# Routing from the unnormalised sum, the first expert's rows gathered by a product, and the first weight buffers moved: one change to a hybrid decoder layer

## The chip, the cores and the metric

The kernel runs on one core of a Trainium2 chip. The core has five engines with queues of their own: TensorE (PE, matrix products; its weight loads are shown apart as PEld), VectorE (DVE), ScalarE (ACT), GpSimd (POOL) and SyncE (SP, which only issues DMAs here). They meet through semaphores. The metric is the device time of one execution in microseconds (us), the median of three runs.

## The reference

One decoder layer over 512 tokens of width 1024, all in float32. Two token mixers read one input projection and are merged by sigmoid gates; then come an output projection, a residual sum with layer norm, a router and a mixture of 16 experts, and a second layer norm. What matters for the change stands from the first norm on:

```python
x = layer_norm(DN_ALPHA * x + merged @ w_out[l], ln1_g[l], ln1_b[l])
moe = grouped_moe(x, w_router, b_router, w_exp_gate[l], w_exp_up[l], w_exp_down[l])
x = layer_norm(DN_ALPHA * x + moe, ln2_g[l], ln2_b[l])

def layer_norm(x, g, b):
    return (x - mu) * rsqrt(var + LN_EPS) * g + b

def shared_group_router(xt, w_router, b_router):
    logits = xt @ w_router + b_router
    # softmax, the group of 4 experts with the best two, the best two experts in it

def grouped_moe(...):
    for e in range(N_EXPERTS):
        h = silu(xt @ w_gate[e]) * (xt @ w_up[e])
        out = out + gates[:, e:e + 1] * (h @ w_down[e])
```

A token goes to two experts. The kernel computes an expert only for the rows that chose it, so it has to route first, and then to collect each expert's rows.

## The kernel before

Every large product is split into three: each operand x is written as hi + lo, with hi a rounded copy that TensorE reads at its full rate, and a product is hi·hi + lo·hi + hi·lo. ACT writes the hi part, DVE the lo part (the difference). For the weights of an expert these two steps are `e_round` (ACT, L1037) and `e_rest` (DVE, L1356).

**Up to the first norm.** The input projection, the two mixers and the branch products run tile by tile (`tile`, L618 to L621; 24 products of 512 columns each for a depth of 1024). The tiles of the gate g_a (counted from `N_GA`) are followed by those of g_r (`N_GR`) and by the second branch's product (`N_BR`). `out_tile(h, t)` (L689) is the output projection for token tile t (128 tokens) and column half h. DVE adds the residual and takes the moments (`residual`), normalises and applies g and b (`norm`, L1365 to L1378), and writes the result x1 in place.

**Routing.** PE transposes each normalised tile (`x1_back`, L713), ACT copies it out (`x1_copy`), PE forms the 16 logits per token (`router`, L726). DVE then works through some 25 small operations (L1460 to L1480): the best experts, the positions of the tokens in each expert's list (a product with a triangular 0/1 matrix, L757 to L761), and for experts 0, 1 and 2 a 0/1 matrix `chosen_by` of list slots against tokens (`listed`). A product of it with the token numbers gives these experts' row lists (`pick_ps`, L815; read by `picked`). POOL gathers their rows with indirect DMAs from `x1d`, a copy of x1 in device memory that SP has stored. The lists of the other experts go through a table in device memory (`tab`, 8 scatters, then read back as `lists`).

**Experts.** Expert b has six weight pieces of 1 MB, here called (b, s): s = 0, 1 gate, s = 2, 3 up, s = 4, 5 down. Each s has one landing buffer `est[s]`, one `ehi[s]` and one `elo[s]`. A landing buffer is free for the next expert's piece when `e_rest` of the piece in it is done (`gu_lo` counts these for s < 4, `d_lo` for s = 4, 5); SP waits for that before it issues the load (`load_expert`, L327 to L344). SP takes its list strictly in order: ... (0, 0), (0, 1), (0, 4), (0, 5), (0, 2), (0, 3), (1, 0), (1, 1), then eight stores of x1 to `x1d`, then (1, 2) to (1, 5), (2, 0) to (2, 3), and from expert 3 on each time (b, 0) to (b, 3), (b - 1, 4), (b - 1, 5). The wait of one load therefore holds back all that stand behind it.

On PE an expert is `rows_t` (8 transposes of its 128 gathered rows), `gate_up` (48 products), `hidden_t` (4 transposes) and `down` (24 products); `down(b - 1)` runs after `gate_up(b)`. Every engine's order around the first experts is written out by hand; from expert 1 or 2 on a loop body `turn` repeats. Products named `warm` fill PE's waits in the routing stage; nothing reads them.

## Time and profile before

| what | value |
|---|---|
| median of three runs (lowest, highest) | 868.54 us (867.75, 870.2) |
| the profiled execution's own time | 869.28 us |
| its span, first to last instruction | 867.6 us |
| PE busy / weight loads / DVE / ACT / POOL | 97% / 79% / 65% / 52% / 8% |
| moved by DMA over the span | 172.14 MB, mean 198 GB/s |
| expert weight loads | 96 of 1 MB, 12.9 to 13.9 us each from issue to landing (median) |
| chain that ended last, by engine | PE 63%, DMA 18%, DVE 12%, ACT 4%, issue 2% |

The profile is one execution. A busy PE includes the `warm` products and says little of whether PE is the limit. The page's slices show two parts: up to about 455 us the DMA moves some 80 to 140 GB/s, and from about 555 us to 800 us it moves 365 to 390 GB/s in every slice. In between lie the output projection, the first norm, the routing and the start of the experts, with DMA rates from 98 to 280 GB/s. The chain that ended last lists, in order of time, what each step had to wait for; in the last part it names PE, DMA, ACT and DVE in turn.

### The profile page before, as it was taken

The numbers are of one execution on the slowest core, as the hardware profiler recorded it, in microseconds if no ns is written. First come the engines' busy times: TensorE is split into PE (matmuls) and PEld (weight loads), VectorE is DVE, ScalarE is ACT, GpSimd is POOL, SyncE is SP. The second block draws the span as 40 slices with busy tenths as digits, with TensorE's granted clock in tenths as the row PEclk, the third lists the DMA queues.
The fourth block names the chain that finished last, engine by engine and source line by source line (L and its number), as shares of the span: only waits on it lengthen the run. The fifth ranks groups of instructions, "written<-read, shape, count | busy, mean of one in ns | idle before, by whom it ended". The sixth has DMA issues, their size and how long they took to land.

```text
span 867.6 us, 11074 instructions
## 1 busy us (share of the span) xinstructions
PE 839.5 (97%) x3810; PEld 688.0 (79%) x3810; DVE 566.9 (65%) x621; ACT 453.4 (52%) x455; POOL 72.4 (8%) x61
## 2 busy tenths in 40 slices
PE   9999999999999999999999998899999999999993
PEld 8788788888888888888888887688888888888751
DVE  4887444444449874423455846699888888889607
ACT  4555434434666653323334142497878777878610
POOL 1000000000000000000000005221122111220100
PEclk9999999999999999999999978999999999999997
DMA  7242324323233333335327653899999999999552
GB/s 202 83 115 80 97 81 138 97 78 116 79 94 102 92 113 96 96 96 178 107 85 276 260 194 98 280 365 389 372 369 366 375 371 378 365 376 370 190 222 97
DMA packets 147346, 172.14 MB, mean 198 GB/s; under 512 B 7554, under 2 KB 90123, under 8 KB 147318
## 3 DMA queue, kind: packets, MB, share of 16 engines
q1 hardware_dynamic: 142214, 161.88, 55.0%
q0 software_dynamic: 5104, 9.90, 3.2%
q8 instruction: 16, 0.26, 0.1%
q14 instruction: 12, 0.10, 0.0%
HBM read 163.99 MB, written 15.24 MB: 207 GB/s over the span
## 4 chain that ended last, share of the span: by engine, by line
PE 63%; DMA 18%; DVE 12%; ACT 4%; issue 2%; SPq 0%; DVEq 0%; ACTq 0%; POOL 0%; POOLq 0%
DMA est<-in_w_exp_gate_dram 18%; PE psA L613 7%; PE psA L614 7%; PE psA L615 7%; DVE elo L1356 6%; PE psB L614 5%; PE psB L615 5%; PE psB L613 5%; ACT ehi L1037 3%; PE psD L613 2%; PE psD L614 2%; PE psD L615 2%; PE psC L614 1%; PE psC L615 1%; PE psC L613 1%
## 5 line engine op out<-in xcount | busy, mean ns | idle before, releaser
L1356 DVE TENSOR_TENSOR elo<-est,ehi 128x2048 fp32r<-128x2048 f32 x96 | 218.5, 2289 | 49.2 <-ACT ehi L1037 49.0
L1037 ACT ACTIVATE ehi<-est 128x2048 fp32r<-128x2048 f32 x96 | 183.1, 1917 | 72.2 <-DMA est<-in_w_exp_gate_dram 25.0
L1157 DVE TENSOR_TENSOR wlo<-wst,whi 128x1024 fp32r<-128x1024 f32 (+1 forms) x76 | 95.0, 1250 | 91.5 <-ACT whi L877 90.4
L877 ACT ACTIVATE whi<-wst 128x1024 fp32r<-128x1024 f32 (+1 forms) x76 | 81.8, 1077 | 71.6 <-PE psB L615 30.6
L784 PE MATMUL psA<-ehi,xe_hi 128*128 128x512 f32 x256 | 101.8, 398 | 2.8 <-DVE xe_lo L1553 2.8
L785 PE MATMUL psA<-elo,xe_hi 128*128 128x512 f32 x256 | 100.3, 392 | 0.0
L786 PE MATMUL psA<-ehi,xe_lo 128*128 128x512 f32 x256 | 100.2, 392 | 0.0
L613 PE MATMUL psB<-xT_hi,whi 128*128 128x512 f32 x208 | 80.9, 389 | 0.0
L614 PE MATMUL psB<-xT_lo,whi 128*128 128x512 f32 x208 | 80.9, 389 | 0.0
L615 PE MATMUL psB<-xT_hi,wlo 128*128 128x512 f32 x208 | 80.9, 389 | 0.0
L784 PEld LDWEIGHTS psA<-ehi,xe_hi 128*128 128x128 f32 x256 | 48.4, 189 | 14.4 <-DVE xe_lo L1553 2.9
L786 PEld LDWEIGHTS psA<-ehi,xe_lo 128*128 128x128 f32 x256 | 48.3, 189 | 10.3
L785 PEld LDWEIGHTS psA<-elo,xe_hi 128*128 128x128 f32 x256 | 48.4, 189 | 9.6
L613 PE MATMUL psA<-xT_hi,whi 128*128 128x512 f32 (+1 forms) x144 | 55.3, 384 | 0.1
L614 PE MATMUL psA<-xT_lo,whi 128*128 128x512 f32 (+1 forms) x144 | 55.2, 383 | 0.0
L615 PE MATMUL psA<-xT_hi,wlo 128*128 128x512 f32 (+1 forms) x144 | 55.2, 383 | 0.0
L805 PE MATMUL psB<-ehi,hT_hi 128*128 128x512 f32 x128 | 51.8, 404 | 1.9 <-DVE hT_lo L1565 1.8
L807 PE MATMUL psB<-ehi,hT_lo 128*128 128x512 f32 x128 | 50.7, 396 | 0.0
L806 PE MATMUL psB<-elo,hT_hi 128*128 128x512 f32 x128 | 50.6, 395 | 0.0
L519 POOL DMA_INDIRECT ys<-yb,lists x16 | 30.5, 1907 | 189.4 <-ACT yb L1098 189.4
L613 PEld LDWEIGHTS psB<-xT_hi,whi 128*128 128x128 f32 x208 | 39.0, 188 | 8.2
L614 PEld LDWEIGHTS psB<-xT_lo,whi 128*128 128x128 f32 x208 | 39.0, 188 | 8.1
(287 smaller groups left out, 1520.8 us busy)
## 6 DMA issues: line engine op xcount, KB each, us to landing
est<-in_w_exp_gate_dram SPq DMA_DIRECT2D x32, 1024.0 KB, 13.7
est<-in_w_exp_down_dram SPq DMA_DIRECT2D x32, 1024.0 KB, 13.9
est<-in_w_exp_up_dram SPq DMA_DIRECT2D x32, 1024.0 KB, 12.9
wst<-in_w_in_dram SPq DMA_DIRECT2D x60, 512.0 KB, 3.9
wst<-in_w_branch_r_dram SPq DMA_DIRECT2D x8, 640.0 KB, 4.4
wst<-in_w_branch_a_dram SPq DMA_DIRECT2D x8, 512.0 KB, 3.6
o_st<-in_w_out_dram SPq DMA_DIRECT2D x8, 512.0 KB, 4.6
x1d<-x SPq DMA_DIRECT2D x8, 512.0 KB, 3.9
```

The source lines that it names most:

```text
L613: pe.matmul(bank, s_hi[:, k, :], m_hi[:, k, :], start=(k == 0), stop=False)
L614: pe.matmul(bank, s_hi[:, k, :], m_lo[:, k, :], start=False, stop=False)
L615: mm = pe.matmul(bank, s_lo[:, k, :], m_hi[:, k, :], start=False, stop=(k == K - 1))
L784: pe.matmul(psA[s // 2], xe_hi[:, q, :], ehi[s][:, k, :], start=(q == 0), stop=False)
L785: pe.matmul(psA[s // 2], xe_hi[:, q, :], elo[s][:, k, :], start=False, stop=False)
L786: mm = pe.matmul(psA[s // 2], xe_lo[:, q, :], ehi[s][:, k, :], start=False, stop=(q == KD - 1))
L805: pe.matmul(psB[s], hT_hi[:, k, :], ehi[4 + s][:, k, :], start=(k == 0), stop=False)
L807: mm = pe.matmul(psB[s], hT_lo[:, k, :], ehi[4 + s][:, k, :], start=False, stop=(k == KF - 1))
L877: A(whi[p][:, 0:K, :], wst[p][:, 0:K, :], ACT.Copy).then_inc(w_hi, 1)
L1037: A(ehi[s][:], est[s][:], ACT.Copy).then_inc(gu_hi if s < 4 else d_hi, 1)
L1157: V.tensor_tensor(wlo[p][:, 0:K, :], wst[p][:, 0:K, :], whi[p][:, 0:K, :], ALU.subtract).then_inc(w_lo, 1)
L1356: V.tensor_tensor(elo[s][:], est[s][:], ehi[s][:], ALU.subtract).then_inc(gu_lo if s < 4 else d_lo, 1)
```

## The change

1. **Router.** The logits are formed from the residual sum before the norm. With r the sum, rstd and mu of a token, and g, b of the norm, the logits are rstd · (r @ (g·w)) − rstd · mu · (1 @ (g·w)) + (b @ w + bias). DVE multiplies the router's weight once by g and once by b (`wr`, `wr_b`); PE sums both over their rows with a matrix of ones, 16 products between the tiles of g_a and those of g_r; DVE keeps the two rows (`folded`), and per token tile a `shift`. PE transposes r (`r_back`, `rows_back`) between the halves of the last `out_tile`s, into the banks that the residual has been read from. The norm is cut: the small statistics stay in `norm`, the two passes over the row become `spread` (for the last token tile `spread_half`, twice, inside the routing).
2. **Expert 0's rows.** DVE writes expert 0's 0/1 matrix in float32 (`first_by`), and PE multiplies x1 by it: 32 products of 128 columns, in two halves, give the gathered rows already transposed. POOL gathers experts 1 and 2 only. Expert 1's rows get buffers of their own (`xe1_hi`, `xe1_lo`).
3. **Weight buffers.** `est[2]`, `est[3]` move to where nothing waits for the output projection's first half, `est[4]`, `est[5]` to where its second half has been; `ehi[3]`, `elo[3]` move too. SP's list changes with it: (0, 2), (0, 3) are issued early, (0, 4), (0, 5) after the last `out_tile`; x1's second copy in `x1d` is stored after (1, 3). The order of the first conversions on ACT and DVE is written anew.

```diff
-        est = [at(f"est{s}", o, [P, 4, DF]) for s, o in enumerate([16, 24, 0, 8, 32, 40])]
-        ehi = [at(f"ehi{s}", o, [P, 4, DF], F32R) for s, o in enumerate([48, 64, 76, 106, 122, 170])]
-        elo = [at(f"elo{s}", o, [P, 4, DF], F32R) for s, o in enumerate([56, 96, 84, 114, 130, 178])]
+        est = [at(f"est{s}", o, [P, 4, DF]) for s, o in enumerate([16, 24, 32, 40, 106, 114])]
+        ehi = [at(f"ehi{s}", o, [P, 4, DF], F32R) for s, o in enumerate([48, 64, 76, 0, 122, 170])]
+        elo = [at(f"elo{s}", o, [P, 4, DF], F32R) for s, o in enumerate([56, 96, 84, 8, 130, 178])]
...
-            for s in (4, 5):
-                load_expert(sp, 0, s)
-            sp.wait_ge(o_done, TT)
             for s in (2, 3):
                 load_expert(sp, 0, s)
             for s in range(2):
                 load_expert(sp, 1, s)
-            for t in range(TT):
+            for t in range(TT - 1):
                 sp.wait_ge(x1_done, t + 1)
                 sp.dma_start(x1d[t * P:(t + 1) * P, :], x1[:, t, :]).then_inc(x1_stored, 16)
+            sp.wait_ge(o_done, HALVES * TT)
+            for s in (4, 5):
+                load_expert(sp, 0, s)
+            sp.wait_ge(x1_done, TT)
+            sp.dma_start(x1d[S - P:S, :], x1[:, TT - 1, :]).then_inc(x1_stored, 16)
+            for s in range(2, 4):
+                load_expert(sp, 1, s)
             for t in range(TT):
-                sp.dma_start(x1d[S + t * P:S + (t + 1) * P, :], x1[:, t, :]).then_inc(x1_stored, 16)
-            for s in range(2, 6):
+                sp.dma_start(x1d[S + t * P:S + (t + 1) * P, :], x1[:, t, :]).then_inc(x1_again, 16)
+            for s in range(4, 6):
...
-            pool.wait_ge(x1_stored, 32 * TT)
-            pool.wait_ge(pick_done, 1)
-            gather(0, pick0[:, 0:1])
-            pool.wait_ge(pick_done, 2)
-            gather(1, pick0[:, 1:2])
+            pool.wait_ge(x1_stored, 16 * TT)
+            for e in (1, 2):
+                pool.wait_ge(pick_done, e)
+                gather(e, pick0[:, e:e + 1], S)
...
+                    pe.wait_ge(folding, 1)
+                    for n in range(2):
+                        for k in range(KD):
+                            mm = pe.matmul(psC[0][:, 0, n * NE:(n + 1) * NE], ones[:], (wr, wr_b)[n][:, k, :],
+                                           start=(k == 0), stop=(k == KD - 1))
+                    mm.then_inc(fold_t, 1)
...
+            def r_back(t, h):
+                pe.wait_ge(r_done, h * TT + t + 1)
+                for k in range(4 * h, 4 * h + 4):
+                    mm = pe.transpose(out_ps[t][:, h, (k % 4) * P:(k % 4 + 1) * P],
...
+            def between_2():
+                rows_back(1)
+                router(0)
+            def between_3():
+                rows_back(2)
+                r_back(3, 0).then_inc(x1_t, 1)
             pe.wait_ge(gr_read, KD)
-            pe.wait_ge(small_landed, 32)
             for t in range(TT):
                 out_tile(0, t)
-            for t in range(TT - 1):
-                out_tile(1, t)
-            x1_back(0)
-            out_tile(1, TT - 1)
+            out_tile(1, 0)
+            out_tile(1, 1, lambda: rows_back(0))
+            out_tile(1, 2, between_2)
+            out_tile(1, 3, between_3)
+            router(1)
+            router(2)
+            r_back(3, 1).then_inc(x1_t, 1)
+            pe.wait_ge(x1T_done, TT)
+            router_part(3, range(0, 4))
+            pe.wait_ge(x1T_done, TT + 1)
+            router_part(3, range(4, KD)).then_inc(logit_done, 1)
             pe.wait_ge(gu_hi, 1)
-            x1_back(1)
-            x1_back(2)
-            router(0)
-            router(1)
-            warm(3)
-            router(2)
-            warm(2)
-            x1_back(3)
-            warm(4)
-            router(3)
-            warm(9)
+            warm(14, psC[1][:, 1, :])
...
+            warm(6, psB[0])
+            pe.wait_ge(x1_done, TT - 1)
+            pe.wait_ge(x1_half, 1)
+            for k in range(KD):
+                if k == 4:
+                    pe.wait_ge(x1_done, TT)
                 for t in range(TT):
-                    mm = pe.matmul(pick_ps[e][:, 0:2], chosen_by[:, e, t, :], tokid[:, t, :],
-                                   start=(t == 0), stop=(t == TT - 1))
-                mm.then_inc(pick_t, 1)
-            warm(14, psB[0])
-            rows_t(0, 0, xe_landed[0], 16)
-            warm(9, psB[0])
-            gate_up(0, first=True)
+                    if k == 0:
+                        pe.wait_ge(first_done, t + 1)
+                    mm = pe.matmul(psC[0][:, k // 4, (k % 4) * P:(k % 4 + 1) * P], x1[:, t, k * P:(k + 1) * P],
+                                   first_by[:, t, :], start=(t == 0), stop=(t == TT - 1))
+                if k == 3:
+                    mm.then_inc(x0_t, 1)
+                    pe.wait_ge(by_done, 1)
+                    picks(1)
+            mm.then_inc(xe_t, 1)
+            gate_up(0, first=True, parts=range(1))
+            pe.wait_ge(by_done, 2)
+            picks(2)
+            gate_up(0, first=True, parts=range(1, 2))
             rows_t(1, 1, xe_landed[1], 16)
+            gate_up(0, first=True, parts=range(2, 4))
+            gate_up(1, parts=range(2), rows=(xe1_hi, xe1_lo))
             hidden_t(0, first=True)
-            gate_up(1)
-            rows_t(2, 0, xe_landed[0], 32)
+            gate_up(1, parts=range(2, 4), rows=(xe1_hi, xe1_lo))
+            rows_t(2, 0, xe_landed[0], 16)
             down(0, first=True)
             hidden_t(1)
...
+            e_round(1, 0)
+            e_round(1, 1)
+            act.wait_ge(xe_t, 2)
+            A(xe1_hi[:], psC[0][:].rearrange("p a (k c) -> p (a k) c", c=P), ACT.Copy).then_inc(xe_h, 1)
+            silu(0, first=True)
+            e_round(0, 5, first=True)
+            e_round(1, 2)
+            e_round(1, 3)
+            hidden_round(0, first=True)
...
+            for v, c0 in ((wr_b, C_BN), (wr, C_G)):
+                chain.link(V.tensor_tensor(v[:], wr[:],
+                                           chan[:, c0:c0 + KD].unsqueeze(2).to_broadcast([P, KD, NE]), ALU.mult))
...
+                chain.link(V.tensor_tensor(st1[:, t, 19:20], st1[:, t, 12:13], st1[:, t, 18:19], ALU.mult))
+                chain.link(V.scalar_tensor_tensor(shift[:, t, :], folded[:, 0, :], st1[:, t, 19:20], folded[:, 1, :],
+                                                  ALU.mult, ALU.subtract))
+            def spread(t):
+                dve.wait_ge(x1_t, t + 1)
...
+            for t in range(TT):
+                dve.wait_ge(logit_done, max(t + 1, TT - 1))
+                ins = V.scalar_tensor_tensor(lb[:, t, :], logit_ps[t], st1[:, t, 18:19],
+                                             shift[:, t, :], ALU.mult, ALU.subtract)
+            chain.link(ins)
...
+            spread_half(TT - 1, 0, x1_half)
...
+            dve.wait_ge(key_done, 1)
+            for t in range(TT):
+                V.tensor_scalar(first_by[:, t, :], slots[:], keys[:, 0, t:t + 1], None, ALU.is_equal
+                                ).then_inc(first_done, 1)
+            spread_half(TT - 1, 1, x1_done)
             listed(1)
-            picked(0)
             listed(2)
...
+            picked(1)
...
+            rows_half(0)
+            rows_half(1)
+            picked(2)
...
+            e_rest(0, 2)
+            e_rest(0, 3)
...
+            e_rest(1, 0)
+            dve.wait_ge(xe_h, 2)
+            V.tensor_tensor(xe1_lo[:], psC[0][:].rearrange("p a (k c) -> p (a k) c", c=P), xe1_hi[:],
+                            ALU.subtract).then_inc(xe_l, 1)
+            e_rest(1, 1)
...
+            hidden(0, first=True)
+            e_rest(0, 4)
+            e_rest(1, 2)
+            e_rest(1, 3)
+            hidden_rest(0)
+            e_rest(0, 5)
+            e_rest(2, 0)
```

On PE, between the tiles of g_a and those of g_r (`wr_91` and `wr_b_160` are the router's weight times g and b, `ones_89` the matrix of ones, `xT`/`whi`/`wlo` the projection's operands). Before:

```order
L683 REGISTER_ALU
L683 COMPARE_AND_BRANCH
L613 MATMUL psB<-xT_hi_72,whi0_68 128x512
L614 MATMUL psB<-xT_lo_73,whi0_68 128x512
L615 MATMUL psB<-xT_hi_72,wlo0_70 128x512
```

Now:

```order
L709 REGISTER_ALU
L709 COMPARE_AND_BRANCH
L698 MATMUL psC<-wr_91,ones_89 128x16 x8
L698 MATMUL psC<-wr_b_160,ones_89 128x16 x8
L633 MATMUL psB<-xT_hi_72,whi0_68 128x512
```

Sixteen products of 16 columns stand in the row of tiles.

On PE, from the positions to the first product of expert 0 (`sel` are the chosen experts, `tokid` the token numbers, `ehi0` the hi part of piece (0, 0)). Before:

```order
L761 MATMUL psB<-sel_152,ones_b_97 128x16 x4
L721 MATMUL psB<-ehi0_174 128x512 x4
L815 MATMUL psA<-tokid_107,chosen_by_197 128x2 x8
L815 MATMUL psD<-tokid_107,chosen_by_197 128x2 x4
L721 MATMUL psB<-ehi0_174 128x512 x14
L772 MATMUL psC<-ident_87,xe0_186 128x128 x8
L721 MATMUL psB<-ehi0_174 128x512 x9
L784 MATMUL psA<-ehi0_174,xe_hi_188 128x512
```

Now:

```order
L795 MATMUL psB<-sel_152,ones_b_97 128x16 x4
L749 MATMUL psB<-ehi0_177 128x512 x6
L864 MATMUL psC<-first_by_203,x1_86 128x128 x16
L851 MATMUL psD<-tokid_107,chosen_by_202 128x2 x4
L864 MATMUL psC<-first_by_203,x1_86 128x128 x16
L822 MATMUL psA<-ehi0_177,xe_hi_191 128x512
```

The transposes of expert 0's gathered rows and the `warm` products that covered the gather are gone; the 32 products with `first_by` stand there, with the list of expert 1 between their halves.

On DVE, the conversions after the routing (elo0 to elo5 are s = 0 to 5; a name's second occurrence is the next expert's piece; `hb` and `hT_lo` belong to expert 0's hidden rows). Before, where (0, 2) was done ahead of the routing:

```order
L1356 TENSOR_TENSOR elo3_183<-est3_171,ehi3_177 128x2048
L1553 TENSOR_TENSOR xe_lo_189<-psC,xe_hi_188 128x1024
L1356 TENSOR_TENSOR elo0_180<-est0_168,ehi0_174 128x2048
L1356 TENSOR_TENSOR elo1_181<-est1_169,ehi1_175 128x2048
L1356 TENSOR_TENSOR elo4_184<-est4_172,ehi4_178 128x2048
L1356 TENSOR_TENSOR elo5_185<-est5_173,ehi5_179 128x2048
L1561 TENSOR_TENSOR hb_191<-sg_190,psA 128x512
```

Now:

```order
L1453 TENSOR_TENSOR elo1_184<-est1_172,ehi1_178 128x2048
L1553 TENSOR_TENSOR chosen_155<-r16_11_119,iota_e_94 128x112
L1556 TENSOR_REDUCE rowsum_156<-chosen_155 128x7
...
L1710 CAST plan_103<-r16_11_119 128x1
L1679 TENSOR_TENSOR hb_196<-sg_195,psA 128x512
L1453 TENSOR_TENSOR elo4_187<-est4_175,ehi4_181 128x2048
L1453 TENSOR_TENSOR elo2_185<-est2_173,ehi2_179 128x2048
L1453 TENSOR_TENSOR elo3_186<-est3_174,ehi3_180 128x2048
L1683 TENSOR_TENSOR hT_lo_198<-psD,hT_hi_197 128x512
L1453 TENSOR_TENSOR elo5_188<-est5_176,ehi5_182 128x2048
```

The conversion of (0, 5), elo5, now stands behind expert 0's hidden rows and behind (1, 2) and (1, 3); ahead of this piece the list now has (0, 2), (0, 3), (1, 0) and expert 1's rows.

## Rows read from the trace of the kernel before

**Rows 1.** Stretches of the program: busy microseconds by engine, granted clock, DMA share, GB/s

```profile
350.00:400.00 50.00, 50.00 (x222) 41.42 (x221) 15.26 (x16) 16.21 (x22) 0.00 (x0) 1.00 0.38 111
504.00:505.00 1.00, 1.00 (x12) 1.00 (x11) 0.96 (x2) 1.00 (x1) 0.00 (x0) 1.00 0.00 0
506.00:507.00 1.00, 1.00 (x5) 0.81 (x3) 1.00 (x1) 0.00 (x0) 0.00 (x0) 0.50 0.53 213
540.00:545.00 5.00, 5.00 (x24) 4.12 (x23) 4.61 (x3) 3.69 (x3) 4.39 (x3) 1.00 0.01 0
547.00:549.00 2.00, 0.00 (x0) 0.00 (x0) 2.00 (x2) 2.00 (x3) 0.00 (x0) 1.00 0.75 191
549.00:551.00 2.00, 1.37 (x6) 1.00 (x7) 2.00 (x3) 2.00 (x2) 0.00 (x0) 0.67 1.04 251
594.10:612.70 18.60, 18.60 (x90) 15.49 (x89) 16.36 (x11) 14.19 (x11) 3.20 (x3) 1.00 1.05 387
612.70:779.05 166.35, 165.44 (x780) 136.43 (x779) 143.72 (x82) 128.93 (x100) 31.49 (x18) 1.00 1.02 372
```

**Rows 2.** Chain that ended last, late expert stage: start, duration, what

```profile
760.58 1.93 ACT ehi L1037
762.53 2.30 DVE elo L1356
764.99 14.04 DMA est<-in_w_exp_gate_dram
...
785.08 0.50 PE psA L784
```

**Rows 3.** Timeline of SP's DMA issues around the first experts (start, duration)

```profile
546.36 2.57 SPq L344 DMA_DIRECT2D est<-in_w_exp_down_dram  x2
548.98 1.56 SPq L344 DMA_DIRECT2D est<-in_w_exp_gate_dram  x2
552.49 3.04 SPq L344 DMA_DIRECT2D est<-in_w_exp_up_dram  x2
```

**Rows 4.** Timeline of ACT: last conversion of expert 2's gate and up

```profile
568.56 3.73 ACT L1037 ACTIVATE ehi<-est 128x2048 fp32r<-128x2048 f32 x2 [0.21 <-DMA est<-in_w_exp_up_dram]
```

**Rows 5.** Timeline of PE: transposes, router, f32 products, first expert product

```profile
500.09 1.03 PE L713 MATMUL psD<-ident,x 128*128 128x128 f32 x8
...
501.84 3.69 PE L726 MATMUL psB<-wr,x1T 128*128 128x16 f32 x32
...
7.96 3.96 PE L581 MATMUL psB<-ones 128*128 128x128 f32 x34
...
534.06 0.50 PE L784 MATMUL psA<-ehi,xe_hi 128*128 128x512 f32 x1 [1.35 <-DVE xe_lo L1553]
```

**Rows 6.** Timeline of DVE from the last norm to expert 1's conversions

```profile
503.06 1.28 DVE L1375 SCALAR_TENSOR_TENSOR x<-x,st,ln_g 128x1024 f32<-128x1024 f32 x1
...
505.58 2.28 DVE L1356 TENSOR_TENSOR elo<-est,ehi 128x2048 fp32r<-128x2048 f32 x1
516.95 0.23 DVE L1439 TENSOR_TENSOR r<-psB,brow 128x64 f32<-128x64 f32 x1 [9.08 <-PE psB L726]
...
520.58 0.31 DVE L1478 TENSOR_SCALAR keys<-sel 128x4 f32<-128x4 bf16 x3
...
521.43 1.38 DVE L1488 TENSOR_SCALAR chosen_by<-slots,keys 128x128 bf16<-128x128 bf16 x8
...
527.31 0.17 DVE L1522 TENSOR_SCALAR dest<-rowsum 128x8 uint32<-128x8 f32 x1
...
529.28 0.24 DVE L1534 SCALAR_TENSOR_TENSOR pick<-r,r 128x4 f32<-128x4 f32 x2
...
530.59 2.28 DVE L1356 TENSOR_TENSOR elo<-est,ehi 128x2048 fp32r<-128x2048 f32 x1
532.78 1.22 DVE L1553 TENSOR_TENSOR xe_lo<-psC,xe_hi 128x1024 fp32r<-128x1024 f32 x1
...
541.84 6.70 DVE L1356 TENSOR_TENSOR elo<-est,ehi 128x2048 fp32r<-128x2048 f32 x3 [0.39 <-ACT ehi L1037]
```

230 lines of the change are left out of this document (144 added, 86 removed).

## The prediction

> **What bounds the kernel now.** I read the slices of the page first, for the change of regime at about 550 us, then the chain, then stretches cut by time, then the timelines of SP, DVE and PE around the first experts. The reader is to see three things.
>
> First, up to the first norm TensorE (PE) sets the pace: in 350 to 400 us it is busy for 50.00 of 50 us, 222 products, 0.225 us each, with the DMA at 111 GB/s [rows 1]. Work added to its queue there moves everything behind it.
>
> Second, from about 549 us the stream of expert weights is the limit, though PE looks busy as well. The DMA share is 1.02 to 1.05 in every long stretch and the rate 372 GB/s over 166 us [rows 1]. The late chain is a loop through one landing buffer: 14.04 us from issue to landing, 1.93 us ACT, 2.30 us DVE, and the next load: 18.4 us for an expert [rows 2]. That is 372 x 18.4 = 6.84 MB, six pieces of 1.05 MB and some rows. PE needs less: 72 products at 0.225 and 12 transposes at 0.11 to 0.13 (eight in 1.03 us at the most [rows 5]) make about 17.6 us. In that regime a stream that starts d us later ends d us later, whatever PE does.
>
> Third, before 549 us the stream stands still for want of landing buffers: share 0.01 in 540 to 545 us, 0.75 in 547 to 549, 1.04 from 549 on [rows 1]. It starts again with (1, 4) at 546.36 and (1, 5) behind it, then (2, 0), (2, 1) at 548.98 and (2, 2), (2, 3) at 552.49 [rows 3]. What let them go were the conversions of (0, 4) and (0, 5) on DVE, two of the three in the stretch that begins at 541.84 and lasts 6.70 us [rows 6].
>
> So the question is not when PE starts on expert 0, but when DVE is done with (0, 5): SP's list is strict, and (2, 0) to (2, 3) stand behind (1, 5), which waits for it. I call that moment T and work it out.
>
> **The change, part by part.**
>
> *The fold.* 16 float32 products of 16 columns are added to PE ahead of the g_r tiles. The router's products have the same shape: 32 rows in 3.69 us are 16 products (each shows as two), 0.11 us a row [rows 5]. So 32 rows, 3.5 us, on the engine that has no idle time there. Nothing hides them; what DVE adds for them (two products of 128 columns) has idle DVE beside it, 15.26 us busy of 50 [rows 1].
>
> *Logits.* Before, the last output product was issued by 500.09 us [rows 5] and DVE began to route at 516.95 [rows 6]. Now 28 transposes stand ahead of that end instead of 8, 20 x 0.11 = 2.2 us, and one router tile, 1.8 us; with the fold it comes at 507.6. Behind it: two router tiles 3.5, four transposes 0.4, half a router tile 0.9 that hides most of the copy of the last transposed half on ACT, the other half 0.9 and some 0.2: 513.5 us. The granted clock is 1.00 (2.4 GHz) in 504 to 505 us and 0.50 (1.2 GHz) in 506 to 507, after transposes and 3.5 us of router products [rows 1, 5]; if it falls as soon here, the rest takes twice as long, 515.2. I take the middle: routing starts at S = 514.4, 2.5 us earlier than before.
>
> *DVE from S to T.* To the end of the first keys as before: 520.58 + 0.31 - 516.95 = 3.9. Two half passes of the norm are added twice, each half of 1.28 us [rows 6]: 2.6, and gaps 0.1. Keys, twelve 0/1 columns and the rest up to the destinations: from 521.43 to 527.48 before, less two or three reads of lists of some 0.15, plus the keys themselves 0.3: 5.9. One list read and the first half of expert 0's lo rows (half of 1.22): 0.85. That is S + 13.4. The gather on PE hides beside it: it can start at S + 6 to 7.5 (first 0/1 columns, six warm products), and 64 rows of the form L581, 0.116 us each [rows 5], take 7.4; its first half is out by S + 11.2, its end between S + 13.4 and S + 15.
>
> Now a wait is added: DVE's second list read (`picked(2)`) waits for PE, which first runs 12 products of (0, 0), 2.7, and the list product, 0.3; with the read 3.25: S + 16.65. Behind it in DVE's queue stand the gate values (from the destinations to the end of the row at 529.28, 2.05), and only then (0, 2) and (0, 3). (0, 2) used to run at 505.58, while DVE had 9.08 us of nothing to do [rows 6]; now it is on the path. Up to T there are eight conversions at 6.70 / 3 = 2.23: 17.85; expert 1's lo rows 1.2; the plan, as before between the gate values and 530.59, 1.1; two products of half a row, 1.25. T = S + 16.65 + 2.05 + 21.4 = S + 40.1. Before, the same conversion was done at 548.5, that is 31.6 after S. ACT is not late for any of these: its e_rounds wait for PE's products of expert 0, and the latest, (1, 3), has about 5 us to spare.
>
> So T = 514.4 + 40.1 = 554.5.
>
> *How late is that for the stream?* Before, two of its loads were let go in the same 2.6 us, and at 549.0 it was saturated. (a) By bytes: in the two microseconds up to 549.0 it had moved 0.38 MB [rows 1]; about 0.65 MB of (1, 4) was left, 1.75 us at 372 GB/s. Now (1, 4) is done by T (it waits for (0, 4) alone, 7.5 us ahead), and the restart takes 2.6 us from issue to full rate, as 546.36 to 549.0. Equal at T = 549.0 + 1.75 - 2.6 = 548.2. (b) By the landing: ACT waited 0.21 us for (2, 3), which landed at 568.5 [rows 4]; now five loads, 5.24 MB, at 372 GB/s are 14.1, with the restart 16.7: equal at T = 551.8. I take 550.0. The stream comes 4.5 us later.
>
> One rule speaks against this. The Trainium skill, "DMA: Bandwidth & Descriptors", section "Bandwidth", measures 425 GB/s for a single core's transfers of 16 MB. By it the stream could run down a delay, and the sum would be the second rival's. The trace shows 372 and, in its best long stretch, 387.
>
> *The other parts.* Earlier loads of (0, 2), (0, 3) gain nothing: the landing buffers are all full by 540 us anyway. Two more small loads at the start are 0.7 us of SP's issue, beside PE. POOL issues one gather less, and its scatters wait for the gate values, now at S + 18.7 = 533, some 3.6 us later than before; the lists they lead to are wanted only with expert 0's output, later still.
>
> **Sum.** 869.28 (the profiled execution) + 4.5 = 873.8. That execution stands 0.74 us above the median of the runs, 868.54; on the median 873.0. Own range: S from 513.5 to 515.2, up to 1.5 us for the end of the gather, equality from 548.2 to 551.8: 1.8 to 8.6 us later, 870.3 to 877.1.
>
> **Rivals.**
>
> *The clock falls in the gather.* If PE runs the 64 rows at 1.2 GHz, as it did at 506 us [rows 1], they take 14.8 instead of 7.4 and the first product of expert 0, then T, come 7.4 us later: 880.4. For it: PE waits for the routing just before, and the clock has fallen in this stage. Against it: 20 warm products run ahead of the gather, and the row of L581 shows the same form at full speed.
>
> *PE decides.* If the stream can run at the rate that PE asks for, 6.84 MB in 17.6 us or 389 GB/s, its delay is made up, and the end follows PE's first product: 534.06 before [rows 5], now at S + 13.4 = 527.8 to 529.3, 4.8 to 6.3 us earlier: 863.0. It decides once the stream gains 0.35 us per expert. For it: 387 GB/s in 594 to 613 us. Against it: 372 in the 166 us behind, with PE idle 0.91 us there and the share at 1.02 [rows 1].
>
> *Nothing to see.* S at its early end, the equality at its late one and the stream making up a part: 0 to 2.6 us later, or the fold's 3.5 us finding cover that I did not see: 868.5 to 871.
>
> **How the numbers follow.** Forecast 0.56, slow gather 0.10, nothing to see 0.20, PE decides 0.14. What a measurement of this kernel can tell from no change is about 0.3%, 2.6 us. Slower: 0.56 less a little of its low end, plus 0.10: 0.64; same 0.21; faster 0.15. The range of 8 in 10 goes from 866.0, most of the faster case outside, to 881.0, which takes the slow gather in.
>
> **What would show it.** The fold as 32 rows of some 0.11 us between the tiles of g_a and g_r with no idle PE; routing on DVE starting near 514.4; first product of expert 0 near 528 to 529; (0, 5) converted near 554.5, and the load of (1, 5) issued right behind it; a DMA share near zero just before; from there a share above 1.0 and the same 18.4 us per expert up to the end. The forecast is wrong if the share falls well below 1 in the expert stage, if a period there is clearly shorter than 18.4 us, or if (0, 5) is converted before 550.

## The result, and the profile after

The changed kernel takes 879.27 us (median of 4 runs, 877.37 to 880.81) where the kernel before, on the same chip, takes 869.37: a ratio of 1.0123, 95% interval 1.0102 to 1.0144, which is 10.7 us. The profiled execution took 880.81 us with a span of 879.2, so it stands 11.5 us above the one of before. Forecast were 873.0, 4.5 us more than before, and 870.3 to 877.1 as the likeliest case's own range: the sign came out, the size is more than twice what was worked out, and one step had no price at all.

The expert stage first, in stretches of time (stretch, its length, busy time of PE, PEld, DVE, ACT and POOL with their instructions, granted PE clock, DMA share, GB/s); it answers to [rows 1].

```profile
540.00:545.00 5.00, 5.00 (x22) 4.12 (x23) 5.00 (x3) 4.97 (x6) 4.39 (x3) 1.00 0.82 271
545.00:550.00 5.00, 5.00 (x23) 4.00 (x23) 4.79 (x9) 1.85 (x1) 4.08 (x4) 1.00 1.16 275
550.00:555.00 5.00, 2.59 (x14) 1.99 (x13) 5.00 (x3) 2.40 (x2) 4.42 (x2) 1.00 0.82 224
555.00:560.00 5.00, 5.00 (x25) 4.12 (x24) 3.88 (x3) 0.00 (x0) 1.90 (x1) 1.00 1.03 138
560.00:565.00 5.00, 5.00 (x26) 4.22 (x25) 0.00 (x0) 0.00 (x0) 0.00 (x0) 1.00 1.03 279
565.00:570.00 5.00, 1.08 (x5) 0.56 (x3) 0.00 (x0) 0.00 (x0) 1.55 (x1) 1.00 0.99 279
570.00:575.00 5.00, 0.00 (x0) 0.00 (x0) 1.99 (x1) 1.91 (x1) 0.00 (x0) 0.53 1.11 269
...
700.00:790.00 90.00, 89.12 (x419) 73.31 (x418) 77.39 (x44) 69.61 (x55) 16.68 (x10) 1.00 1.03 373
```

The reader is to see two columns that part company. From 555 to 575 us the DMA share is about 1, as in the stream's steady state, but the rate is 138 to 279 GB/s instead of 372: 2.6 MB short, 7.0 us of stream. The DMA engines are occupied and move little. Before, the same share went with 344 and 390 GB/s from 550 us on:

```profile
550.00:555.00 5.00, 4.68 (x15) 3.77 (x16) 5.00 (x4) 1.26 (x2) 1.41 (x1) 0.69 1.06 344
555.00:560.00 5.00, 5.00 (x24) 4.14 (x23) 0.27 (x1) 0.00 (x0) 0.58 (x1) 1.00 1.05 390
```

From 700 to 790 us all is as it was, 373 GB/s, and the chain still walks through one landing buffer in some 18.4 us [rows 2] (start, duration, who):

```profile
759.79 13.88 DMA est<-in_w_exp_gate_dram
773.70 1.93 ACT ehi L1092
775.65 2.30 DVE elo L1453
778.11 13.77 DMA est<-in_w_exp_gate_dram
```

So the loss is made in the restart of the stream and carried to the end. SP's issues there, in its timeline (start of the first, duration of the row), answering to [rows 3]:

```profile
539.85 2.57 SPq L361 DMA_DIRECT2D est<-in_w_exp_up_dram  x2
542.46 2.00 SPq L463 DMA_DIRECT2D x1d<-x  x4
551.70 7.59 SPq L361 DMA_DIRECT2D est<-in_w_exp_down_dram  x2
559.34 1.05 SPq L361 DMA_DIRECT2D est<-in_w_exp_gate_dram  x2
560.44 6.72 SPq L361 DMA_DIRECT2D est<-in_w_exp_up_dram  x2
```

And ACT's rounding of expert 2's pieces, with its wait in brackets, answering to [rows 4]; the first row, of (2, 0), is the kernel before's, the two others the changed kernel's:

```profile
560.19 1.92 ACT L1037 ACTIVATE ehi<-est 128x2048 fp32r<-128x2048 f32 x1 [8.93 <-DMA est<-in_w_exp_gate_dram]
...
571.07 1.91 ACT L1092 ACTIVATE ehi<-est 128x2048 fp32r<-128x2048 f32 x1 [18.14 <-DMA est<-in_w_exp_gate_dram]
580.94 3.71 ACT L1092 ACTIVATE ehi<-est 128x2048 fp32r<-128x2048 f32 x2 [0.30 <-DMA est<-in_w_exp_up_dram]
```

(1, 5) and (2, 0) go out 10.4 us later than before, (2, 0) is rounded 10.9 us later, and (2, 3) 12.4 us later, 580.94 against 568.56 [rows 4]. What stands ahead of (1, 4) in SP's list from 539.85 on are (1, 2) and (1, 3), which went out at 509.84 and 533.27 before, and the second copy of the rows: 4.2 MB. At 372 GB/s they would have been through by about 551, an estimate from these rows, just ahead of (1, 4) at 551.70; at the 271, 275 and 224 GB/s of the first three stretches they were not. What else is in flight between 540 and 575 us stands on GpSimd (POOL): the eight scatters of 8-byte rows into the table, and the load of the lists that waits for them. POOL's timeline of the kernel before:

```profile
529.80 1.02 POOL L531 DMA_INDIRECT tab<-pick,dest  x1 [3.50 <-DVE pick L1534]
...
537.85 0.97 POOL L531 DMA_INDIRECT tab<-pick,dest  x1 [0.30 <-issue]
...
545.05 1.55 POOL L538 DMA_DIRECT2D lists<-tab  x1
```

And of the changed kernel:

```profile
537.90 2.81 POOL L553 DMA_INDIRECT tab<-pick,dest  x1 [0.39 <-DVE pick L1662]
...
548.71 0.97 POOL L553 DMA_INDIRECT tab<-pick,dest  x1 [0.31 <-issue]
...
555.02 1.90 POOL L553 DMA_INDIRECT tab<-pick,dest  x1 [0.30 <-issue]
566.17 1.55 POOL L557 DMA_DIRECT2D lists<-tab  x1 [9.25 <-DMA tab<-pick,dest]
```

The first scatter is 8.1 us later, the list load 21.1. Five of the eight issues took 0.96 or 0.97 us before, while DVE stood idle for its 5 us, and two beside conversions 2.61 and 1.90; now seven take 1.9 to 3.0 beside DVE's conversions, and the one of 0.97 at 548.71 lies for the most part between two of them. Before, the scatters went out from 529.80 to 542.30, where the stream had little or nothing to load (share 0.20, 0.59 and 0.01 in the three stretches of 5 us from 530 on); now they and 2 MB of stores, the second copy of the rows (L463, formerly at 506 us), run into its restart.

### The profile page after: what moved, and what is told of

It reads as the page before. It is cut to its first block, busy times and chain, and to the rows that moved or that the text cites. A ratio compares the mean times of both kernels' runs of the same rounds, so it can differ in the third digit from the quotient of the medians.

```text
span 879.2 us, 11195 instructions
## 1 busy us (share of the span) xinstructions
PE 841.1 (96%) x3869; PEld 691.6 (79%) x3869; DVE 570.7 (65%) x638; ACT 454.0 (52%) x458; POOL 75.6 (9%) x60
## 4 chain that ended last, share of the span: by engine, by line
PE 67%; DMA 16%; DVE 10%; ACT 3%; issue 2%; SPq 1%; DVEq 0%; ACTq 0%; POOL 0%; POOLq 0%
DMA est<-in_w_exp_down_dram 10%; PE psA L633 7%; PE psA L634 7%; PE psA L635 7%; DMA est<-in_w_exp_gate_dram 6%; PE psB L635 5%; PE psB L633 5%; PE psB L634 5%; DVE elo L1453 5%; ACT ehi L1092 3%; PE psA L822 2%; PE psA L823 2%; PE psA L824 2%; PE psD L633 2%; PE psD L635 2%
## 5 line engine op out<-in xcount | busy, mean ns | idle before, releaser
L824 PEld LDWEIGHTS psA<-ehi,xe_lo 128*128 128x128 f32 x256 | 48.4, 189 | 10.4
L635 PEld LDWEIGHTS psB<-xT_hi,wlo 128*128 128x128 f32 x208 | 39.4, 189 | 8.2
```

The source lines that it names most:

```text
L635: mm = pe.matmul(bank, s_lo[:, k, :], m_hi[:, k, :], start=False, stop=(k == K - 1))
L824: mm = pe.matmul(psA[s // 2], x_lo[:, q, :], ehi[s][:, k, :], start=False, stop=(q == KD - 1))
```

## The experiments

A ratio is to the kernel before in the same runs, and so are the differences in us. T is the moment DVE has converted (0, 5), as in the prediction. In the diffs words in brackets or in place of code stand for code that is cut.

### One part of the change alone: the fold

```diff
                 if N0 == N_GR:
                     pe.wait_ge(hg_done, KR)
+                    (16 products of ones with wr into an unused bank)
```

> The kernel before with one part of the change alone: the sixteen f32 products of 16 columns (the all-ones tile against the router's weight, twice) stand on TensorE ahead of the second gate's tiles, and nobody reads what they give; the router, the gather and all buffers are as before. Theory (what is late on TensorE up to the norm is late at the end, because T, the conversion of down half (0,5), moves with it and the stream is full after T): the changed kernel's trace shows 3.5 us for the sixteen and then about 1.8 us of products at a lower granted clock, so T and the end come 5.3 us later: 874.7 (873.5 to 876). Rival 1 (only the 3.5 us of the products count, the clock comes back for nothing): 872.9. Rival 2 (a later start is made up by the weight stream): 869.4, no change.

Measured: 872.64 us, ratio 1.0046 (1.0028 to 1.0064): 2.4 to 5.6 us, below the 873.5 to 876 expected. The sixteen take 3.64 us, and behind them the clock falls, as this stretch shows:

```profile
362.00:366.00 4.00, 4.00 (x13) 3.08 (x12) 0.38 (x1) 0.00 (x0) 0.00 (x0) 0.57 0.45 129
```

The same stretch of the changed kernel with the fold spread (below), where it does not fall:

```profile
362.00:366.00 4.00, 4.00 (x24) 3.44 (x24) 0.24 (x1) 1.54 (x2) 0.00 (x0) 1.00 0.23 68
```

13 products in 4 us, at a granted clock between 1.2 and 2.4 GHz on the average; the kernel before has 19 in the same stretch at 1.00. (The 24 of the second row can't be set against the 13: they hold the fold's narrow products, each shown as two.) The output products come 5.4 us later (first of the second half's third tile 493.67 instead of 488.30), as expected; but routing starts only 3.8 us later (520.73): the router's stage ran at a granted clock of 0.73 and 0.59 in 510 to 520 us, where it had 0.53 and 0.50 in 505 to 515 before. T moves by 3.8. Rival 1's figure came out, for a reason that neither theory named.

### One part of the change alone: the late second copy

```diff
-            for t in range(TT):   (second copy, ahead of (1, 2))
             load (1, 2), (1, 3)
+            for t in range(TT):   (second copy, behind (1, 3))
             load (1, 4), (1, 5)
```

> The kernel before with one part of the change alone: the second copy of the rows is issued behind (1,2), (1,3) in SyncE's list, as the changed kernel has it, instead of right behind the first copy (the first three gathers read the first copy alone, the later ones wait for the second). Router, gather and conversions as before; it goes out at about 536 instead of 506. New theory (stores beside the table's scatters and ahead of the stream's restart cost the stream): the stores run from 536 to 545 beside (1,3) and the scatters, which come in later than 545, the list load and gather(3) with them; the stream restarts at 546 beside what is left of these: 3 to 5 us, 873 (871 to 875). Rival 1 (T decides): 869.4, as T does not move. Rival 2 (the stores fit into 536 to 546, where the share was 0.01 to 0.6, and the rest is not disturbed): 869.4 too, with the scatters landed by 545.

Measured: 874.41 us, ratio 1.0074 (1.0053 to 1.0094): 4.6 to 8.2 us where 3 to 5 were expected, with T where it was (547.8). The stores now run beside the scatters, in a stretch that had been idle, and yet it is slow (stretches of this kernel):

```profile
540.00:545.00 5.00, 5.00 (x27) 4.21 (x26) 4.61 (x3) 2.92 (x3) 3.98 (x2) 1.00 1.10 127
545.00:550.00 5.00, 1.91 (x9) 1.27 (x7) 5.00 (x5) 4.62 (x4) 0.00 (x0) 0.80 1.10 174
```

The list load goes out at 553.70 instead of 545.05, (2, 0) is rounded from 565.80 instead of 560.19. With T unmoved, T can't be the only cause. The scatters' issues are as before, five of them at 0.97 us and the last over at 541.53: the stretch is slow with issues no slower than before, and ahead of the list load. The two parts alone make 4.0 and 6.4 us, and the whole change 10.7; that they add up was not tried.

### Three ways of letting the stream go earlier

(0, 5) ahead on DVE; the fold spread; expert 2's gate and up ahead of expert 1's down halves in SP's list.

```diff
             e_rest(0, 4)
+            e_rest(0, 5)
             e_rest(1, 2)
             e_rest(1, 3)
             hidden_rest(0)
-            e_rest(0, 5)
```

> The changed kernel with one conversion moved on VectorE: the low part of down half (0,5) right behind that of (0,4), ahead of (1,2) and (1,3). Theory (T sets the end): T comes 2 conversions and the small hT_lo earlier, about 554 instead of 558.9, SyncE issues (1,5) and (2,0), (2,1) 5 us earlier, while (2,2), (2,3) wait for (1,2), (1,3) that now end at about 558; the end comes 3 to 5 us earlier: 875.3 (874 to 877). Rival 1 (TensorE's order decides: expert 1's up products now wait 2.3 us longer): 879.3 to 881.5. Rival 2 (the table scatters and the second copy of the rows crowd the stream, whenever it is released): 879 within 1.

```diff
-  16 products in a row ahead of the g_r tiles
+  in product(), for the first two g_r tiles: one of the 16 ahead of each k
```

> The changed kernel with the same sixteen products of the fold spread over the first two tiles of the second gate, one ahead of every three products of 512 columns, instead of sixteen in a row. Theory: the 3.5 us of the products stay, the lower clock behind them (about 1.8 us) goes, T and the end come that much earlier: 877.5 (876.5 to 878.5). Rival 1 (the clock's fall there has another cause, or time lost ahead of the norm is hidden): 879.3. Rival 2 (a product of 16 columns costs less between others, its 0.11 us a row being a turn-round of the array): down to 874.

```diff
+            for s in range(4): load_expert(sp, 2, s)
             for s in range(4, 6): load_expert(sp, 1, s)
-            for s in range(4): load_expert(sp, 2, s)
```

> The changed kernel with one exchange in SyncE's list: expert 2's gate and up pieces (2,0) to (2,3) are issued ahead of expert 1's down halves (1,4), (1,5), as the loop for the later experts has them. Theory (the strict list holds the stream back: (1,5) waits for the conversion of (0,5), and what stands behind it waits too): (2,0) and (2,1) go out at about 544 to 548 when (1,0) and (1,1) are converted, the 550 to 560 stretch carries about 370 GB/s instead of 224 and 138, and the end comes about 5 us earlier: 874.3 (872.5 to 876.5). Rival 1 (the rate there is held down by the table scatters and not by the list): 879 within 1. Rival 2 (TensorE decides, and expert 1's down halves come too late for it): 881 or more.

Measured: 882.34 us (1.0151, 1.0104 to 1.0198), 878.31 (1.0111, 1.0075 to 1.0148) and 881.4 (1.0137, 1.0097 to 1.0178): none differs measurably from the change itself (1.0123). The first and the third miss their forecasts of 875.3 and 874.3; the second lies where it was forecast (876.5 to 878.5), with T 2.4 us earlier, but can't be told from 879.27. The third's 881.4 is also its second rival's figure, expert 1's down halves coming too late for TensorE; the time does not tell these apart. In the first T came 5.4 us earlier, at 553.5, and (2, 0), issued at 554.01 instead of 559.34, was rounded from 570.40 instead of 571.07. In the third (2, 0) went out 15 us earlier and was rounded from 566.64. What is let go earlier stands longer in the DMA engines.

### What holds the loads back: the scatters delayed

The third of these kernels, with GpSimd's scatters waiting until (2, 1) has been rounded:

```diff
             pool.wait_ge(dest_done, 1)
+            pool.wait_ge(gu_hi, 10)
             for n in range(2):
```

> The changed kernel with expert 2's gate and up pieces ahead of expert 1's down halves in SyncE's list, as in the run e4_gate_first, and the eight scatters of the table held back on GpSimd until (2, 1) has been rounded, so that they cannot run beside the stream's restart. What is read is the landing of (2, 0), not the end (lists come late, expert 0's output waits for them, and the end will be later). Theory (8-byte scatters that run beside the weight loads hold these down to 90 to 140 GB/s between 555 and 560): without them (2, 0), issued at 544, has some 4.7 MB ahead of and with it, 12.6 us at 372 GB/s: it is rounded from about 557 instead of 566.6, and no stretch after 545 with a share near 1.0 is under 200 GB/s. Rival 1 (the stores of the second copy, written beside loads, are what is slow): it lands at 563 to 567 as before, with the same slow stretch. The end under either: 880 to 900.

Measured: (2, 0) rounded from 556.75 instead of 566.64; the end, late as said, 887.05 us. (The two executions are from two chips, on which the kernel before takes 867.98 and 868.66 us.) The stretches without the hold:

```profile
545.00:550.00 5.00, 5.00 (x23) 4.16 (x23) 4.79 (x8) 1.75 (x1) 4.39 (x3) 1.00 1.17 262
550.00:555.00 5.00, 2.58 (x14) 1.98 (x13) 5.00 (x3) 2.40 (x2) 4.39 (x3) 1.00 0.89 281
555.00:560.00 5.00, 5.00 (x28) 4.19 (x27) 3.45 (x3) 0.00 (x0) 1.50 (x1) 1.00 1.04 97
560.00:565.00 5.00, 5.00 (x24) 4.17 (x23) 0.00 (x0) 0.00 (x0) 0.00 (x0) 1.00 1.05 300
```

The same with it; from 562 us on the scatters are issued here too (565 to 570 us, not shown, has 370 GB/s):

```profile
545.00:550.00 5.00, 5.00 (x24) 4.12 (x23) 4.79 (x8) 2.61 (x2) 0.00 (x0) 1.00 1.00 353
550.00:555.00 5.00, 2.71 (x15) 2.09 (x14) 5.00 (x3) 1.29 (x2) 0.00 (x0) 1.00 1.04 408
555.00:560.00 5.00, 5.00 (x28) 4.25 (x27) 4.66 (x4) 2.46 (x2) 0.00 (x0) 1.00 1.04 394
560.00:565.00 5.00, 5.00 (x24) 4.13 (x23) 4.58 (x4) 4.70 (x5) 2.48 (x2) 1.00 1.05 387
570.00:575.00 5.00, 5.00 (x24) 4.14 (x23) 2.04 (x1) 0.00 (x0) 4.09 (x4) 1.00 1.00 186
575.00:580.00 5.00, 1.88 (x9) 1.23 (x7) 0.00 (x0) 0.00 (x0) 1.39 (x2) 0.98 0.97 195
```

Same share, same loads, same stores: 4.7 MB in 20 us with the scatters, 7.7 without, and the low rate moves to where the scatters went. Stores and loads without scatters run at 353 and 408 GB/s. The difference, 3.0 MB, is 8.1 us of stream. Neither the list load nor an issue under way is needed for the low rate, as POOL's timeline with the hold shows: the rate is 195 GB/s in 575 to 580 us, while the last scatter's issue is over at 576.70 and the list load goes out only at 586.45.

```profile
575.73 0.97 POOL L554 DMA_INDIRECT tab<-pick,dest  x1 [0.30 <-issue]
586.45 1.55 POOL L558 DMA_DIRECT2D lists<-tab  x1 [9.75 <-DMA tab<-pick,dest]
```

Nor do the scatters fill the engines with packets of their own. The queues of the changed kernel from 556 to 560 us (packets, MB, share of the 16 engines; the hardware queue carries SyncE's DMAs, the software queue GpSimd's), and last the hardware queue of the kernel before from 552 to 556:

```profile
q1 hardware_dynamic: 172, 0.35, 96.5%
q0 software_dynamic: 11, 0.00, 1.4%
...
q1 hardware_dynamic: 759, 1.51, 103.3%
```

GpSimd's packets take 1.4% of the engines' time. SyncE's, of 2 KB in both, take 0.36 us each instead of 0.087, worked out from these lines.

### Putting it back

The second copy early; then gate values early, with gather(2) between the scatters; then the copy early with the list order and the spread fold; then all of it, with (0, 2) converted in DVE's 3.9 us of waiting ahead of the routing, in either order of SP's list.

```diff
+            second copy of the rows            (copy early)
             load (1, 2), (1, 3)
-            second copy of the rows
```

> The changed kernel with one exchange in SyncE's list: the second copy of the rows (four stores of 512 KB from x1 into the second half of x1d) is issued right behind the store of the last block of rows, at about 527, ahead of (1,2), (1,3), while the DMA engines stand idle; in the changed kernel it is issued at 542.5. New theory (the stream, not T, decides: exchanges of SyncE's and VectorE's order that let (1,5) and (2,0) go 5 to 15 us earlier left the end where it was, and the trace shows a share near 1.0 at 90 to 280 GB/s from 545 to 570 whatever was issued; 2 MB of stores and the table's scatters, which now run beside them, are what fills the time): 2 MB at 372 GB/s are 5.6 us, scatters that no longer run beside stores come in sooner, (2,0) lands 6 to 9 us earlier than 571, end 872 (870 to 874.5). Rival 1 (T decides, T does not move): 879. Rival 2 (the scatters alone fill the time and the stores cost their 5.6 us wherever they stand, since (1,2) then lands later): 878 to 880.

```diff
             rows_half(0)
+            gate values, dest_done             (gates early)
             rows_half(1)
             picked(2)
-            gate values, dest_done
```

> The changed kernel with the gate values computed between the two half-row lo's on VectorE, ahead of the second list read, and GpSimd's gather(2) put between the first four and the last four scatters. In the trace a scatter's issue took 0.97 us while VectorE had no conversion running and 1.9 to 3.0 beside one, in both kernels. Theory (the scatters are late because their issue runs beside VectorE's conversions, and late scatters hold the stream's restart): the first goes out at 534.5 instead of 537.9, the last at about 552 instead of 555, the conversions start 1.5 us earlier, T at 557; the list load is issued 3 us earlier than 566; end 877 (875 to 879). Rival 1 (no gain while the second copy of the rows runs beside them): 879. Rival 2 (the lo of the second half comes too late for TensorE): 880.

> The changed kernel with three of the edits at once: the second copy of the rows early, expert 2's gate and up pieces ahead of expert 1's down halves in SyncE's list, and the fold spread over the second gate's first two tiles. New theory: with the stores out of the way the stream is free from about 545, and now it counts when SyncE may issue: (2,0), (2,1) go out at about 542 to 546 instead of 556, so the two edits that gave nothing alone give something here, 3 to 5 us more than the early copy alone: 868.5 (866 to 872). Rival 1 (what is left of the scatters and the list load still holds the stream; these two edits give nothing here either): as with the early copy alone, within 1 us. Rival 2 (T decides): 877.

```diff
+                if t == TT - 1:
+                    e_rest(0, 2)               (in norm, ahead of the wait for std)
                 dve.wait_ge(std_done, t + 1)
```

> The changed kernel with everything that frees the stretch from 526 to 570: the second copy of the rows early, the gate values early and gather(2) between the scatters, (0, 2) converted in VectorE's idle time ahead of the routing, the fold spread, and expert 2's gate and up pieces ahead of expert 1's down halves. Theory (two things hold the stream, T by way of SyncE's list, and the scatters beside the restart; each alone gives little because the other is hardly earlier): T at about 552, the last scatter at about 546, list load by 552, (2, 0) and (2, 1) issued at about 540 and landed by 551; from there one expert in 18.4 us as before: against the kernel before, where (2, 0) landed at 560.1, up to 9 us less; with the restart as slow as it was, 5: 864 (859 to 869). Rival 1 (scatters cost the stream what they cost wherever they stand): 872 to 875, as in the run e6_three. Rival 2 (after the restart TensorE, not the stream, sets the pace, and gains nothing from earlier loads): 868 to 870.

> As e10_all, but with SyncE's list in the changed kernel's order, expert 1's down halves ahead of expert 2's gate and up pieces. Theory (both T and the scatters hold the stream): here T counts fully again; T at 552, scatters in by about 552, so end = 869.4 + (552 - 548.5) = 872.9 less what the quieter restart gives back, 871 (868.5 to 874). Rival 1 (the order of the list makes no difference once scatters and copy are early): as e10_all, within 1 us.

Measured: copy early 878.66 us (1.0113, 1.0063 to 1.0163), a miss by 6.7 us; gates early 882.04 (1.0142, 1.0098 to 1.0185), a miss by 5; three edits 874.66 (1.0067, 1.0047 to 1.0086), a miss by 6.2; all 869.0 (1.0023, 1.0007 to 1.0039); all in the old list order 874.64 (1.0078, 1.0049 to 1.0107), a miss by 3.6. One edit alone gives nothing that can be measured. The account that fits is that T and the scatters hold the stream at nearly the same moment, and that the scatters' issue stays slow beside the conversions (gates early: 0.97 to 2.99 us, the list load still at 565.86). Together they take back 8.7 of 10.7 us. The list's order, worth nothing alone, is worth some 5 us here. All at once came out 5 us above the 864 expected: list load at 555.49, not 552, and 185 GB/s at a share of 1.05 in 550 to 555 us. The 869.0 is also the figure of that run's second rival, TensorE as the limit behind the restart; against it stand 374 GB/s at a share of 1.03 from 700 to 790 us, as before, with PE idle for 1.1 us there.

### The kernel before, let go earlier

```diff
             def turn(b, prev=True, first=False):
+                if first:
+                    e_rest(b, 4)
+                    e_rest(b, 5)
                 e_rest(b + 1, 0)
                 e_rest(b + 1, 1)
-                if first: (both)
```

> The kernel before with one exchange on VectorE: the low parts of (0, 4) and (0, 5), whose high parts have been ready since 521.6, are made right behind expert 0's rows, in the 5.1 us in which VectorE otherwise waits for (1, 0) (534.0 to 539.1), instead of behind (1, 1). Theory (what holds the stream is when its list lets it go, and what scatters run beside it): T at 538.5 instead of 548.5, (1, 4), (1, 5) go out at 536.3 and 538.5, (2, 0), (2, 1) at 541.5 and 544.1; until the last scatter and the list load are in (about 553) the stream runs at half its rate, so of the 10 us some 4 to 6 come through; (2, 0) is rounded from about 554.5 instead of 560.2, end 864 (861 to 867). Rival 1 (T by itself decides): 859.5. Rival 2 (the scatters, which in the kernel before ran with nearly nothing beside them, are now in the stream's way, and the list load behind them comes so late that the early start is given back): 868 to 870.

Measured: 867.24 us, ratio 0.9991 (0.9972 to 1.0011): no change that can be told, as rival 2 has it. The profiled execution is one of the short ones, 864.72 us; the twelve go from 864.69 to 869.14, those of the kernel before from 864.31 to 870.27. T is at 537.6, 10.9 us earlier, and POOL's timeline shows what that costs:

```profile
533.23 3.00 POOL L531 DMA_INDIRECT tab<-pick,dest  x1 [0.30 <-issue]
...
545.74 0.97 POOL L531 DMA_INDIRECT tab<-pick,dest  x1 [0.30 <-issue]
...
555.10 1.54 POOL L538 DMA_DIRECT2D lists<-tab  x1 [7.04 <-DMA tab<-pick,dest]
```

Two stretches of the same kernel:

```profile
540.00:545.00 5.00, 5.00 (x27) 4.21 (x26) 3.36 (x3) 2.88 (x3) 4.39 (x3) 1.00 1.00 221
550.00:555.00 5.00, 5.00 (x20) 4.06 (x19) 3.96 (x4) 2.36 (x2) 0.00 (x0) 0.84 0.91 174
```

The conversions moved beside the scatters: the third scatter's issue rose from 0.97 to 3.00 us, the list load came 10 us later, and the stream started into the scatters. No version here beats the kernel before measurably.

### What the end follows

The profiled executions of all kernels with the same order of SP's list, where the load of (2, 0) released ACT; times in us, worked out from the rows of DVE, POOL and ACT:

| kernel | T | list load out | (2, 0) rounded from | span | span less rounding |
|---|---|---|---|---|---|
| before | 548.5 | 545.1 | 560.2 | 867.6 | 307.4 |
| fold alone | 552.3 | 551.1 | 564.3 | 870.9 | 306.6 |
| copy late alone | 547.8 | 553.7 | 565.8 | 872.5 | 306.7 |
| all, old order | 555.7 | 551.7 | 565.6 | 872.8 | 307.2 |
| copy early | 555.7 | 559.2 | 568.1 | 877.0 | 308.9 |
| (0, 5) ahead | 553.5 | 566.5 | 570.4 | 880.5 | 310.1 |
| changed kernel | 558.9 | 566.2 | 571.1 | 879.2 | 308.1 |
| fold spread | 556.5 | 565.4 | 571.5 | 879.6 | 308.1 |
| gates early | 559.6 | 565.9 | 575.9 | 882.5 | 306.6 |

The last column is constant within 3.5 us while the landing moves by 15.7: in this order of the list the end follows the landing. From T to the rounding it is 9.9 to 18.0 us: T alone does not give it. With expert 2's gate and up ahead, (2, 0) by itself does not give the end: in the run with everything it is rounded from 553.63, 6.6 us ahead of the kernel before, with the span 867.4, as (1, 4) and (1, 5) now stand behind it.

## Why the prediction was right or wrong

The measured 879.27 us lies in the range of 866.0 to 881.0 by luck: its upper part was there for the slow gather, which did not happen, and the likeliest case's own range ended at 877.1.

*What bounds the kernel: right in its main line.* The late stream is the limit, nothing of a delay is made up (373 GB/s, the same 18.4 us), and the earlier start of PE on expert 0 buys nothing. That disposes of the second rival. No long stretch here comes near the 425 GB/s cited from the Trainium skill, "DMA: Bandwidth & Descriptors", section "Bandwidth". The first rival fell too: the 64 rows of the gather ran at 0.117 and 0.119 us each, in PE's timeline, which answers to [rows 5]:

```profile
525.11 3.73 PE L864 MATMUL psC<-first_by,x 128*128 128x128 f32 x32
528.78 3.82 PE L864 MATMUL psC<-first_by,x 128*128 128x128 f32 x32
532.35 0.47 PE L822 MATMUL psA<-ehi,xe_hi 128*128 128x512 f32 x1
```

*The fold: a term too small.* 3.5 us as worked out [rows 5], and behind it some 1.8 us of products at a lower clock, which had no price. The clock's fall after router products stood in [rows 1] and was used for the router, not for products of the same shape elsewhere.

*S: missed, 517.95 instead of 514.4.* 1.9 us came with the last output product (router(1) starts at 509.49, forecast 507.6). The rest is the router's tail, where the last four transposes and router(3) ran at a lower clock (0.73 in 510 to 515 us, 0.50 in 515 to 520): 1.09 us for the four, which were put at 0.4, and 3.44 us for router(3)'s 16 rows, put at 1.8 at full clock.

*S to T: right, 40.9 against 40.1 us.* With it the wait for the second list, forecast to end at S + 16.65, ended at S + 17.8, as DVE's timeline shows [rows 6]:

```profile
517.95 0.23 DVE L1576 SCALAR_TENSOR_TENSOR r<-psB,st,shift 128x16 f32<-128x16 f32 x1 [0.87 <-PE psB L754]
...
535.49 0.22 DVE L1610 TENSOR_SCALAR pick<-psD 128x1 uint32<-128x1 f32 x1 [1.54 <-PE psD L851]
...
556.60 2.28 DVE L1453 TENSOR_TENSOR elo<-est,ehi 128x2048 fp32r<-128x2048 f32 x1
```

T = 558.9, 4.4 later than forecast; first product of expert 0 at 532.35, not 528 to 529.

*From T to the stream: the step that failed.* With the measured T the equality at 550.0 gives 8.9 us, 878.2 against 880.81, and one could leave it there as a mis-sized S. The experiments do not allow it. With T at 553.5, in the run with (0, 5) ahead, the same rule gives 872.8, and its profiled execution took 882.19. "The restart takes 2.6 us from issue to full rate", "(1, 4) is done by T" and "a DMA share near zero just before" were read from the kernel before, where little else was in flight; they do not hold here. The share before T was 0.82 to 1.16, and full rate came from 575 us, 16 us after T. One reading under (a) was wrong as well: little of the 0.38 MB before 549.0 was (1, 4). From 547 to 549 us 0.25 MB of it went over GpSimd's queue, where expert 2's gathered rows were in flight, and 0.13 over SyncE's. With 0.92 MB left, (a) gives 548.9 instead of 548.2.

*"The other parts" had the cause in them and gave it no price.* The scatters were seen to move, by 3.6 us, and judged by when their lists are wanted, not by what they would run into; they moved by 8.1 and the list load that waits for them by 21. The second copy, moved in SP's list from 506 to behind (1, 3), was not counted at all, though it is 2 MB ahead of the stream's restart: 5.6 us at 372 GB/s, and 4.6 to 8.2 measured by itself in the kernel before. (Put back by itself in the changed kernel it gives nothing measurable.) Nor were (1, 2) and (1, 3), another 2.1 MB, which wait for the later conversions of (0, 2) and (0, 3). All of these had been hidden: they ran in or ahead of the idle stretch that the prediction itself had shown.

What stays open: how the 8-byte writes hold back the loads' packets; the runs show that they do, without the list load and with issues no slower than in the kernel before. Nor was it tried whether the parts' costs add, or what the later loads of (1, 2) and (1, 3) cost by themselves.

## What to carry over

A transfer that is moved has two prices, its bytes and what it runs beside; follow it to where it lands, above all if it was hidden in a stretch where the limiting queue stood still. Read a DMA share together with its GB/s: a share of 1.0 at 138 GB/s is a different state from 1.0 at 372. And test "X releases the bottleneck" by releasing it earlier: where that gives nothing, a second holder stands behind it.

## What was not expected of the hardware

Eight scatters of 128 rows of 8 bytes took the weight stream from 394 to 97 GB/s at the same DMA share of 1.04 (555 to 560 us, with and without the hold). What happens inside the DMA engines no run here shows. The Trainium skill, "SBUF — State Buffer", section "SBUF: two separate sides", says that the descriptors of a DMA issued from GpSimd are written by GpSimd, that a VectorE operation in a two-port mode locks GpSimd out of the port for this, and gives 620 ns alone and 3100 ns beside a copy. The trace shows the like beside another operation, the difference of two SBUF tiles: 0.97 us alone, 1.9 to 3.0 beside a conversion. The same section has DMAs issued by SyncE run at full speed alongside VectorE. The trace agrees while no scatter is in flight (394 GB/s with VectorE busy for 4.66 of 5 us); with the scatters under way SyncE's loads fell to a quarter, in 560 to 565 us of the changed kernel to 279 GB/s with VectorE idle.

Products of 16 columns, 3.5 us of them in a row, were followed by a granted clock of 0.57 over 4 us; one of them ahead of every three products of 512 columns left it at 1.00 (362 to 366 us).
